# Eight adaLN modulation chunks of the second layer: multiplied on TensorE two stages earlier instead of on VectorE beside the projections

## The diff under test

The eight later chunks of layer 1's modulation are loaded right after the first four, and multiplied on TensorE by the routine that those already use. Chunks 4 to 7 (the mixer's gate and the shift of the expert part) follow in the key selection stage, chunks 8 to 11 (the expert part's scale and gate) in the triangular inverse, one chunk behind each of the first four levels. New matmuls spread a gate row over the partitions (`spread_row`) or gather the expert part's columns (`sum_ffn_parts`). In layer 1's projections the products on VectorE and the sums on TensorE are gone, and the stage uses four pairs of PSUM banks instead of three. A wait is added in a branch of the experts that is entered only when an expert has more tokens than its slots hold.

```diff
 # order of the chunks
                 group("ada_second")
-                for j in range(4):
+                for j in range(12):
                     ada_chunk(1, j)
...
                     cols_of(A["gla_w_in"][0], 0, KD, [(512 * j, 512 if j < 6 else 16)])
-                    if j < 4:
-                        vector_chunk(1, 4 + 2 * j)
-                        vector_chunk(1, 5 + 2 * j)
...
+        def spread_row(dst, part):
+            return nc.tensor.matmul(dst[:, :], pick.to_broadcast([P, P]), part, start=True, stop=True)
+
+        def sum_ffn_parts(dst, parts):
+            for half in range(2):
+                for k in range(KD):
+                    last = nc.tensor.matmul(dst[half * 64:half * 64 + 64, k:k + 1], parts[:, half, k::KD], pick, start=True, stop=True)
             return last
...
 # key selection: TensorE
                         pe.wait_ge(parts_copied.sem, parts_copied.at(4))
                         sum_row_parts(bank[0], parts).then_inc(picked.up(), 1)
+                        for j in range(4):
+                            arrived(pe, c0 + 4 + j)
+                            if j == 3:
+                                pe.wait_ge(parts_copied.sem, parts_copied.at(5))
+                            condition_products(c0 + 4 + j, bank[second_banks[j]], cond).then_inc(chunk_used.up(), 1)
+                        pe.wait_ge(parts_copied.sem, parts_copied.at(8))
+                        for j in range(2):
+                            spread_row(bank[4 + j], parts[:, j, :])
+                        sum_ffn_parts(bank[1], parts[:, 2:4, :]).then_inc(picked.up(), 1)
                         for t in range(TT):
                             pe.wait_ge(normal.sem, normal.at(t + 1))
...
 # key selection: VectorE, after the 64 keys are found
                         nc.vector.scalar_tensor_tensor(mod[1][:, 0, :], mod[1][:, 0, :], 1.0, col("norm_mix", 8, KD), ALU.add, ALU.mult)
+                        dve.wait_ge(picked.sem, picked.at(2))
+                        nc.vector.tensor_tensor(mod[1][:, 3, :], bank[1][:, 0:KD], ada_bias[:, 1, 2, :], ALU.add)
+                        for j in range(2):
+                            cols = gates[1][:, 0, j * 512:(j + 1) * 512]
+                            nc.vector.tensor_tensor(cols, bank[4 + j][:, :], cols, ALU.add)
                         step(nc.vector.tensor_scalar(keep[:, :, :], score[:, :, :], TAKEN, -NEG, ALU.is_equal, ALU.mult))
...
 # key selection: ScalarE
+                        for j in range(4):
+                            act.wait_ge(chunk_used.sem, used0 + 4 + j + 1)
+                            nc.scalar.copy(parts[:, j, :], bank[second_banks[j]][:, :]).then_inc(parts_copied.up(), 1)
...
 # triangular inverse: ScalarE, at the end of level n
+                                if n <= 4:
+                                    act.wait_ge(chunk_used.sem, used0 + n)
+                                    nc.scalar.copy(parts[:, n - 1, :], bank[(0, 7)[n % 2]][:, :]).then_inc(parts_copied.up(), 1)
...
 # triangular inverse: VectorE
+                                if n == 5:
+                                    dve.wait_ge(picked.sem, picked.at(1))
+                                    cols = gates[1][:, 1, 0:512]
+                                    nc.vector.tensor_tensor(cols, bank[0][:, :], cols, ALU.add)
+                            dve.wait_ge(picked.sem, picked.at(2))
+                            cols = gates[1][:, 1, 512:1024]
+                            nc.vector.tensor_tensor(cols, bank[7][:, :], cols, ALU.add)
+                            nc.vector.tensor_tensor(mod[1][:, 2, :], bank[5][:, 0:KD], ada_bias[:, 1, 3, :], ALU.add).then_inc(vector_steps.up(), 1)
+                            dve.wait_ge(vector_steps.sem, vector_steps.n)
+                            nc.vector.scalar_tensor_tensor(mod[1][:, 2, :], mod[1][:, 2, :], 1.0, ffn_gain[:, 1, :], ALU.add, ALU.mult)
...
 # triangular inverse: TensorE, at the end of level n
+                                if n <= 4:
+                                    arrived(pe, c0 + n - 1)
+                                    if n > 2:
+                                        pe.wait_ge(parts_copied.sem, parts_copied.at(n - 2))
+                                    condition_products(c0 + n - 1, bank[(0, 7)[n % 2]], cond).then_inc(chunk_used.up(), 1)
+                                elif n == 5:
+                                    pe.wait_ge(parts_copied.sem, parts_copied.at(4))
+                                    spread_row(bank[0], parts[:, 2, :]).then_inc(picked.up(), 1)
+                                else:
+                                    spread_row(bank[7], parts[:, 3, :])
+                                    sum_ffn_parts(bank[5], parts[:, 0:2, :]).then_inc(picked.up(), 1)
...
 # layer 1's projections
-                with ExitStack() as st_a:
-                    acc = sb(st_a, "ada_acc", [P, 2, 2, 512])
-                    def sum_kind(n):
-                        return lambda pe: ada_sum(pe, acc, n, (bank[6], bank[7]))
-                    def modulate(dve, evacuated):
-                        for n in range(4, 8):
-                            ada_products(dve, acc, 2 * n)
-                            ada_products(dve, acc, 2 * n + 1)
-                            if n > 4:
-                                ada_keep(dve, n - 1, (bank[6], bank[7]))
-                        ada_keep(dve, 7, (bank[6], bank[7]))
-                    project_stage(None, [...], hT, pairs=3,
-                                  tensor_work={1: sum_kind(4), 2: sum_kind(5), 3: sum_kind(6), 4: sum_kind(7)}, vector_work=modulate, at=gla_at)
+                project_stage(None, [...], hT, at=gla_at)
```

More of the change, by code:

```diff
@@ L413, in sum_row_parts @@
                     last = nc.tensor.matmul(dst[:, 4 * j + m:4 * j + m + 1], parts[:, j, m * P:(m + 1) * P], pick, start=True, stop=True)
+            return last
+        def spread_row(dst, part):
[4 more added lines that the diff above has]
+                    last = nc.tensor.matmul(dst[half * 64:half * 64 + 64, k:k + 1], parts[:, half, k::KD], pick, start=True, stop=True)
             return last
@@ L894, in even_mixer @@
                     sparse_attention(mixed, qr, kr, ir, vb, small, qb, kb, cond, acc)
-                delta_rule(mixed, conv, za, small)
+                delta_rule(mixed, conv, za, small, cond, acc)
         def convolve(dve, raw, conv, tiles, weights, bias, convolved):
@@ L995, in sparse_attention @@
                 c0 = first["ada_second"]
-                frees(c0, 4)
+                frees(c0, 8)
                 used0 = chunk_used.n
+                second_banks = (1, 4, 5, 1)
                 parts = acc[:, :, :, :].rearrange("p a b n -> p (a b) n")
@@ L1012, in _ @@
                     def _(sp):
-                        fill_ring(sp, c0 + 3)
+                        fill_ring(sp, c0 + 7)
                     @block.tensor
@@ L1119, in _, with delta_rule @@
                             ins.then_inc(probsT_ready.up(), 1)
-        def delta_rule(mixed, conv, za, small):
+        def delta_rule(mixed, conv, za, small, cond, acc):
             U = TT * H
             with ExitStack() as st:
-                gates = sb(st, "gdn_gates", [P, 8, U])
-                beta, g, gc, egc, kscale, tmp, tmp2 = (gates[:, i, :] for i in range(7))
+                gdn = sb(st, "gdn_gates", [P, 8, U])
+                beta, g, gc, egc, kscale, tmp, tmp2 = (gdn[:, i, :] for i in range(7))
                 invT = sb(st, "invT", [P, U, P])
@@ L1148, in _ @@
                                 dve.wait_ge(vector_steps.sem, vector_steps.n)
-                            nc.vector.scalar_tensor_tensor(gates[:, 5, :], g, -1.0, g, ALU.mult, ALU.max).then_inc(softened.up(), 1)
+                            nc.vector.scalar_tensor_tensor(gdn[:, 5, :], g, -1.0, g, ALU.mult, ALU.max).then_inc(softened.up(), 1)
                             dve.wait_ge(rooted.sem, rooted.at(1))
@@ L1157, in _ @@
                             dve.wait_ge(vector_steps.sem, vector_steps.n)
-                            nc.vector.scalar_tensor_tensor(g, g, 0.0, gates[:, 5, :], ALU.max, ALU.add).then_inc(vector_steps.up(), 1)
+                            nc.vector.scalar_tensor_tensor(g, g, 0.0, gdn[:, 5, :], ALU.max, ALU.add).then_inc(vector_steps.up(), 1)
                             dve.wait_ge(vector_steps.sem, vector_steps.n)
@@ L1192, in _ @@
                             act.wait_ge(softened.sem, softened.at(1))
-                            nc.scalar.activation(gates[:, 5, :], gates[:, 5, :], ACT.Exp, scale=-1.0)
+                            nc.scalar.activation(gdn[:, 5, :], gdn[:, 5, :], ACT.Exp, scale=-1.0)
                             nc.scalar.activation(vec[:, 0, :], vec[:, 0, :], ACT.Exp)
@@ L1196, in _ @@
                             act.wait_ge(scalar_steps.sem, scalar_steps.n)
-                            nc.scalar.activation(gates[:, 5, :], gates[:, 5, :], ACT.Ln, bias=1.0).then_inc(exp1.up(), 1)
```

(26 more changed lines are left out.)

## What the kernel has to compute

```python
cond = jax.nn.silu(c)                              # (1, 1024)
for layer in range(2):
    mod = cond @ ada_w[layer] + ada_b[layer]       # ada_w[layer]: 1024 x 6144
    sh_m, sc_m, gt_m, sh_f, sc_f, gt_f = jnp.split(mod, 6, axis=-1)
    h = modulate(rms_norm(x, norm_mix[layer]), sh_m, sc_m)
    mix = even_mixer(h, ...) if layer % 2 == 0 else gla_mixer(h, ...)
    x = x + gt_m[:, None, :] * mix
    h = modulate(rms_norm(x, norm_ffn[layer]), sh_f, sc_f)
    x = x + gt_f[:, None, :] * hier_moe(h, ...)
```

## Where the time went without the edit

| | before |
|---|---|
| median of 3 runs | 2306.92 us (2299.83 to 2311.35) |
| the profiled execution | 2298.13 us, span 2296.1 us |
| TensorE (PE) busy | 1928.5 us, 84% |
| VectorE (DVE) busy | 737.9 us, 32% |
| ScalarE (ACT) busy | 347.8 us, 15% |
| DMA | 592.30 MB, mean 258 GB/s over the span |
| granted TensorE clock, mean | 0.92 of full speed |

### Its profile

The page is one execution under the profiler, slowest core; times in us unless marked ns, Lnnn a source line. Parts: engine busy times, 40 slices in busy tenths (PEclk is TensorE's granted clock), DMA queues, the critical chain, the costliest instruction groups (busy, mean ns, idle before and its releaser), DMA issues.

```text
span 2296.1 us, 27824 instructions
## 1 busy us (share of the span) xinstructions
PE 1928.5 (84%) x11538; PEld 1260.1 (55%) x11538; DVE 737.9 (32%) x1614; ACT 347.8 (15%) x688; POOL 7.9 (0%) x12
## 2 busy tenths in 40 slices
PE   6996775999999994965789999999569998889987
PEld 4655643665555553534446555555258884558753
DVE  1766533222122215537222221222323040511092
ACT  1112111111101011022111111101011131301160
POOL 0000000000000000000000000000000000000000
PEclk8997887999999997976789999999879999999989
DMA  9993011999999996930159999999683434066100
GB/s 356 377 287 147 1 38 66 428 429 429 429 429 429 428 425 249 381 125 0 73 246 429 429 428 429 428 429 429 246 299 121 147 138 151 3 129 228 56 1 28
DMA packets 161987, 592.30 MB, mean 258 GB/s; under 512 B 47596, under 2 KB 55408, under 8 KB 137216
## 3 DMA queue, kind: packets, MB, share of 16 engines
q1 hardware_dynamic: 127280, 561.57, 61.3%
q10 hardware_dynamic: 33488, 25.59, 3.5%
q0 software_dynamic: 1152, 4.19, 0.5%
HBM read 573.44 MB, written 17.89 MB: 258 GB/s over the span
## 4 chain that ended last, share of the span: by engine, by line
PE 53%; DMA 30%; DVE 10%; ACT 2%; issue 2%; DVEq 1%; SPq 1%; ACTq 0%; POOL 0%; POOLq 0%; PEldq 0%
DMA ring<-in_exp_w_dram 27%; PE bank L692 15%; PE bank L1747 9%; PE bank L681 7%; PE bank L783 6%; PE bank L1767 3%; PE bank L1726 2%; PE bank L399 1%; DMA ring<-in_ada_w_dram 1%; PE bank L701 1%; DMA taken_rows<-expert_out,route_rows 1%; DVE pair_probs L2667 1%; DVE pair_probs L2682 1%; PE bank L1756 1%; PE bank L705 1%
## 5 line engine op out<-in xcount | busy, mean ns | idle before, releaser
L1747 PE MATMUL bank<-ring,own_tokens 128*64 128x256 f32 x4096 | 469.0, 383 | 55.9 <-DMA ring<-in_exp_w_dram 52.9
L1747 PEld LDWEIGHTS bank<-ring,own_tokens 128*64 128x64 f32 x4096 | 307.3, 137 | 233.9 <-DMA ring<-in_exp_w_dram 90.5
L692 PE MATMUL bank<-hT,ring 128*128 128x256 f32 (+1 forms) x1552 | 338.7, 380 | 6.4 <-ACTq L159 6.4
L692 PEld LDWEIGHTS bank<-hT,ring 128*128 128x128 f32 (+1 forms) x1552 | 294.0, 190 | 49.7 <-issue 5.3
L1767 PE MATMUL bank<-ring,own_hiddenT 128*64 128x512 f32 x1024 | 233.8, 597 | 4.0 <-issue 0.5
L1855 DVE TENSOR_TENSOR own_hidden<-bank,own_silu 128x256 f32<-128x256 f32 x64 | 27.2, 425 | 481.4 <-ACT own_silu L1803 481.4
L681 PE MATMUL bank<-ring,hT 128*128 128x512 f32 (+2 forms) x416 | 171.8, 573 | 0.0
L1767 PEld LDWEIGHTS bank<-ring,own_hiddenT 128*64 128x64 f32 x1024 | 75.8, 136 | 120.5 <-issue 120.5
L1726 PE MATMUL bank<-xn_kept,member 128*64 128x512 f32 x528 | 128.4, 607 | 11.2 <-issue 11.2
L681 PEld LDWEIGHTS bank<-ring,hT 128*128 128x128 f32 x416 | 79.3, 191 | 88.2 <-issue 83.4
L1803 ACT ACTIVATE own_silu<-bank 128x256 f32<-128x256 f32 x64 | 24.6, 384 | 555.1 <-PE bank L1747 555.1
(11 more groups left out here) (530 smaller groups left out, 1763.5 us busy)
## 6 DMA issues: line engine op xcount, KB each, us to landing
ring<-in_exp_w_dram SPq DMA_DIRECT2D x192, 2048.0 KB, 21.8
ring<-in_ada_w_dram SPq DMA_DIRECT2D x24, 2048.0 KB, 21.1
ring<-in_hawk_w_in_dram SPq DMA_DIRECT2D x15, 2048.0 KB, 8.0
expert_out<-own_out ACTq DMA_DIRECT2D x128, 128.0 KB, 8.5
ring<-in_even_w_in_dram SPq DMA_DIRECT2D x7, 2048.0 KB, 19.3
ring<-in_gla_w_in_dram SPq DMA_DIRECT2D x6, 2048.0 KB, 15.0
ring<-in_nsa_w_in_dram SPq DMA_DIRECT2D x5, 2048.0 KB, 7.8
ring<-in_even_w_out_dram SPq DMA_DIRECT2D x2, 2048.0 KB, 10.8
```

What stands on the lines that cost most here:

```text
L692: last = nc.tensor.matmul(pair[m // 2][0:rows, (m % 2) * T:(m % 2 + 1) * T], w[:, k, m * P:m * P + rows], src[:, k, :], start=(k == 0), st ...
L1747: last = nc.tensor.matmul(bank[2 + q][halves[half], part * FE // 2:(part + 1) * FE // 2], own[:, q, k % 4, k // 4, :], w[:, k, cols], star ...
```

## Measured

Run time went up by 0.62%.

The changed kernel takes 2316.40 us (median of 18 runs, 2311.09 to 2324.72); the kernel before takes 2302.27 us in as many runs beside it (2295.91 to 2311.35). The ratio is 1.0062, 95% interval [1.0052, 1.0072]: about 14 us slower. The profiled execution took 2314.01 us, its span is 15.9 us longer than that of before.

What follows compares the result with a forecast made beforehand. TensorE was taken to bound layer 1's projection, and its added work to delay the serial path in key selection and the inverse: 9.5 + 9.2 - 7.9 = +10.8 us, giving 2317 us, range 2305 to 2326.

Steps and rivals of the forecast that it cites:

- VectorE's products are off the path; the gain is the four sums between projections, 7.9 us.: Layer 1's projection: TensorE bounds it; removing VectorE's products gives nothing by itself, removing four sums gains 7.9 us.
- Key selection costs 9.5 us: VectorE waits about 8 us ahead of the mask, then adds for 1.5 us.: Key selection: VectorE waits about 8 us for TensorE, then adds gate halves (1.28) and a column row (0.2): 9.5 us.
- The second sum was priced at 2.1 us: Key selection: TensorE's added sum behind the four more chunks and two row spreads, taken as 2.1 us.
- Four chunks of products were priced at 7.07 us: Key selection: four more chunks multiplied on TensorE cost another 7.07 us, by the rows for such operations.
- The inverse costs 9.2 us: 1.3 a level in four levels, 0.5 in the fifth, 3.5 behind the last.: Triangular inverse: 1.77 us of products a level, partly hidden by idle 0.48; 5.2 in all, plus 0.5 and 3.5: 9.2 us.
- The end was put too short: Triangular inverse, after the last level: 0.94 + 2.1 us of TensorE and some 0.5 of VectorE lie bare, 3.5 us.
- The loads count for nothing.: Weight loads: they move where DMA is nearly idle, and the ring is full again before the experts; nothing counted.
- the way to the other side that was named: Layer 1's experts: chunks land earlier, experts run ahead some 20 us, kernel ends near 2298 us; chance of faster 0.09.

## Afterwards

### Why the forecast of the mechanism was right, and its sum too small

**The cause.** The eight chunks went from an engine that had time to spare into two stages that are serial chains, where TensorE's added work holds up what waits behind it. In key selection VectorE had to wait 10.4 us for TensorE's second sum before it could write the attention mask; the stage got 12.8 us longer. In the triangular inverse the levels got 5.4 us longer and the end of the stage 4.6 us. Against these 22.8 us, layer 1's projections got 7.8 us shorter. That leaves +15; the medians of 18 runs each differ by 14.1 us, and stages that do the same work as before differ by up to 3.2 us either way. Three runs bear it out. With the wait moved behind the row maxima, key selection got 6.0 us shorter and the ratio fell from 1.0062 to 1.0040 [1.0024, 1.0055]. With the first four of the chunks put back, the mask came exactly as early as before the change (21.4 us into the stage). With the last four put back, the inverse had its old length within 0.2 us.

**"VectorE's products are off the path; the gain is the four sums between projections, 7.9 us."** Right: 46 us of VectorE's work went away, and the stage got 7.8 us shorter. That it now uses four pairs of PSUM banks instead of three was not tried apart; the sums account for the whole gain.

**"Key selection costs 9.5 us: VectorE waits about 8 us ahead of the mask, then adds for 1.5 us."** The step is right, its size too small: 12.8 us. Three terms:

- The second sum was priced at 2.1 us, by a row of the old sum with the same number and shape of matmuls. It took 3.55 us. The old loop wrote the lower and the upper 64 partitions in turn, the new one eight times the lower, then eight times the upper. With only the two loops exchanged it took 2.09 us. The Trainium skill, page "TensorEngine Tiling (Array Packing)", section "Key Properties", says that different tiles of the array can load weights and multiply in parallel; for neighbours on different halves the two rows, 2.09 and 3.55 us, agree.
- Four chunks of products were priced at 7.07 us, as for the first four. They took 8.40 us, since they followed the first sum, 4 us of matmuls with one column, and began at the lower clock level: granted 0.53 over their first 2.9 us, 1.00 after that. In the three variants that keep these four chunks in the stage they took 8.36, 8.48 and 9.80 us.
- Behind the mask the stage was another 1.0 us longer; one group of probability times value took 3.19 us instead of 2.21, at a granted clock of 0.63 over that stretch where it was 0.72 before.

**"The inverse costs 9.2 us: 1.3 a level in four levels, 0.5 in the fifth, 3.5 behind the last."** Right within a microsecond: 5.4 in the levels and 4.6 behind them. The levels came out as reckoned from one product group minus the idle time that it fills. The end was put too short, by 1.1 us, since the sum there was mis-priced by 1.45 us as well.

**"The loads count for nothing."** Right as far as the traces show it: in key selection no wait for the ring appears, and the way to the other side that was named, experts that run ahead by some 20 us because their weights land earlier, did not come. Layer 1's experts were 1.9 us faster, but by the clock and not by loads: their first multiplication took 7.13 us at granted clock 1.00 instead of 8.81 at 0.81. With half of the chunks put back it took 8.81 or 8.68 us, and the gain was gone.

**What the sum left out: the clock of stages that do the same work.** The forecast counted nothing for them. In the traced executions the norms behind key selection, with the inverse up to its levels, took 2.0 us less than before, the delta rule's output with the output projection 3.2 us more, layer 1's experts 1.9 us less. These come close to cancelling here, but not in each variant: with the first four chunks put back the kernel won only about 4 us (ratio 1.0044 [1.0027, 1.0061]) where 8.8 were expected (12.8 of key selection less 4.0 for two sums that come back), with layer 1's first projections at granted clock 0.95 that had run at 1.00. The +3.2 us belong to the change: the three kernels that end the inverse with the sum of 3.55 us, each traced once, lost 3.2 to 3.3 us there (granted 0.80 in each, 0.89 before), the one in which that sum takes 2.09 us lost 1.4, and the one without this work lost nothing. The -2.0 us appeared in only two of five changed kernels, and nothing here shows why. What decides in each place whether the clock is high or low at a stage's start is not settled by these runs. The Trainium skill, page "TensorE: Matmul & The Clock Gate", Part 1, says that the point at which the clock rises is not tied to the kernel and shifts from run to run. No run here shows that, since each kernel was traced once; between kernels the same 64 matmul records took 7.13, 8.68 and 8.81 us.

**The total.** Forecast +10.8 us, measured +14.1. That the forecast time, 2317 us, is close to the measured 2316.4 us owes something to chance: it started from a median of three runs, 2306.92 us, and over 18 runs the kernel before has 2302.27 us. The forecast gave a change within half a per cent the better chance, 0.5 against 0.41 for a slower kernel; the kernel got slower by 0.62% [0.52, 0.72].

### What to carry to other kernels

Work is cheapest on the engine that nobody waits for, even if another engine multiplies in a third of the time (the eight chunks' products took VectorE 48 us and take TensorE some 16): before moving it, look up who waits for whom in the stage that receives it, and compare the end of the added work with the time at which the result is wanted. If it must go there, place the wait for it as late as the program allows; here that shortened the stage by 6.0 us, and the kernel by about 5, without one instruction less. A price taken from a row holds only where the order of the instructions around it is the same too, and not the shape alone: the same kind of sum took 2.09 or 3.55 us, the same products 7.07 or 8.40.

### What the runs showed of the hardware

- 16 matmuls with 64 output rows and one column took 2.09 us when they wrote the two halves of the partitions in turn, and 3.55 us half by half, at the same granted clock of 1.00. The 3.55 us were the same with 388 GB/s of DMA beside them and with none.
- 4 us of one-column matmuls, with TensorE busy all the time by its rows, were followed by a granted clock of 0.53 over the next 2.9 us.
- The 1.7 us won at the first multiplication of layer 1's experts were still won at the end of the stage, 1.9 us over some 480 us of which 400 ran beside loads at 429 GB/s.
